# Gate projections ahead of the first input projection, and weight products and pooling re-placed in the first mixer

### Which function is being tuned?

```python
def reference(x, mem, ...):
    y = hybrid_mixer(x, ...)
    x = layer_norm(ALPHA * x + y, ln1_g, ln1_b)
    y = memory_cross_attention(x, mem, w_q, w_k, w_v, w_o)
    x = layer_norm(ALPHA * x + y, ln2_g, ln2_b)
    y = squared_relu_mlp(x, w1, w2)
    return layer_norm(ALPHA * x + y, ln3_g, ln3_b)

def hybrid_mixer(x, ...):          # x: 4 x 4096 x 2048, w_in: 2048 x 3072
    u_pool, u_lru, u_gate = split(x @ w_in, [1024, 1024, 1024])
    y_pool = multiscale_pool(u_pool, w_pool, b_pool, pool_scale)  # windows 2, 4, 8, 16; 4 maps 256 x 256
    h = rg_lru(causal_depthwise_conv(u_lru), w_a, w_x, lam)       # 8 heads of 128, scan over time
    return concatenate([y_pool, h * gelu(u_gate)]) @ w_out
```

### What does the change do?

All eight gate groups of pass 0 now stand ahead of projection 0. The 32 product blocks reach to step 22 (before: step 20), the pools stand in steps 16 to 20 (before: 16 to 22) and the maps in 20 to 22. Each pooled channel group of pass 0 writes one of seven mix buffers in turn (before: four). The two output weight blocks that take the place of the own tokens in RG wait for projection 23 besides the last pool. The small weights `w_a`, `w_x` and `w_pool` are laid out by partition ahead of the launch, and the first two are loaded behind the first projection weights; the own tokens are loaded one product block earlier.

```diff
--- before.py
+++ after.py
@@ -59,19 +59,17 @@
 
 
 FILL0 = {s: [] for s in range(24)}
-FILL0[0] = [("gate", 6)]
-FILL0[1] = [("gate", 7)]
-for _s, _i in ((3, 0), (4, 1), (5, 2), (6, 3), (7, 5), (8, 6), (9, 8), (10, 9), (11, 11), (12, 12), (13, 14), (14, 15),
-               (15, 17)):
-    FILL0[_s] = kvs(_i, {6: 5, 8: 8, 10: 11, 12: 14, 14: 17}.get(_s, _i + 1))
-FILL0[16] = kvs(18, 20) + [("pool", 0), ("pool", 1)]
-FILL0[17] = kvs(20, 23) + [("pool", 2)]
-FILL0[18] = kvs(23, 26) + [("pool", 3)]
-FILL0[19] = kvs(26, 29) + [("pool", 4), ("map", 0)]
-FILL0[20] = kvs(29, 32) + [("map", 1), ("pool", 5)]
-FILL0[21] = [("pool", 6)]
-FILL0[22] = [("map", 2), ("pool", 7)]
-FILL0[23] = [("map", 3)]
+for _s, _lo, _hi in ((3, 0, 1), (4, 1, 2), (5, 2, 3), (6, 3, 5), (7, 5, 6), (8, 6, 8), (9, 8, 9), (10, 9, 11), (11, 11, 12),
+                     (12, 12, 14), (13, 14, 15), (14, 15, 17), (15, 17, 18), (16, 18, 19), (17, 19, 20), (18, 20, 22),
+                     (19, 22, 24), (20, 24, 26), (21, 26, 29), (22, 29, 32)):
+    FILL0[_s] = kvs(_lo, _hi)
+FILL0[16] += [("pool", 0), ("pool", 1)]
+FILL0[17] += [("pool", 2), ("pool", 3)]
+FILL0[18] += [("pool", 4), ("pool", 5)]
+FILL0[19] += [("pool", 6)]
+FILL0[20] += [("map", 0), ("pool", 7), ("map", 1)]
+FILL0[21] += [("map", 2)]
+FILL0[22] += [("map", 3)]
 FILL1 = {0: [("gate", 2)], 1: [("gate", 3)], 2: [("gate", 4), ("gate", 5)], 3: [("gate", 6), ("gate", 7)],
          4: [("pool", 0), ("pool", 1)], 5: [("pool", 2), ("map", 0), ("pool", 3)],
          6: [("pool", 4), ("map", 1), ("pool", 5)], 7: [("pool", 6), ("map", 2), ("pool", 7), ("map", 3)]}
@@ -79,7 +77,7 @@
 
 def mixer_order(p):
 
-    order = [("gate", j) for j in range(6)] + [("proj", 0)] if p == 0 else [("proj", 24), ("gate", 0), ("gate", 1)]
+    order = [("gate", j) for j in range(8)] + [("proj", 0)] if p == 0 else [("proj", 24), ("gate", 0), ("gate", 1)]
     for s in range(NSTEP[p]):
         if s + 1 < NSTEP[p]:
             order.append(("proj", G0[p] + s + 1))
@@ -178,9 +176,9 @@
     pp_d = dram("pp", [128, NPP])
     lnp = dram("lnp", [6, 128, D])
     wall = dram("wall", [NWB, 128, 4096])
-    w_a = dram("w_a", [8, 128, 128])
-    w_x = dram("w_x", [8, 128, 128])
-    w_pool = dram("w_pool", [4, 256, 256])
+    w_a = dram("w_a", [128, 8 * 128])
+    w_x = dram("w_x", [128, 8 * 128])
+    w_pool = dram("w_pool", [128, 4 * 2 * 256])
     out_d = dram("out_tok", [TOK, D], kind="ExternalOutput")
     m_s = dram("m_s", [4, 128, 4096], BF16, kind="Internal")
     v_s = dram("v_s", [4, 128, 4096], BF16, kind="Internal")
@@ -248,8 +246,8 @@
             b = 6144 + (f % 2) * 2048 + n * 1024
             return AB[:, b:b + 1024]
 
-        def mix_at(p, mb):
-            b = 1024 * mb if p == 0 else 24576 + 1024 * mb
+        def mix_at(p, cc):
+            b = 1024 * (cc % 7) if p == 0 else 24576 + 1024 * (cc % 4)
             return (X if p == 0 else RG)[:, b:b + 1024]
 
         def bank(b):
@@ -325,7 +323,7 @@
                         else (u[0], _p, u[1] // 2) if u[0] in ("gate", "pool") else None)
                 if u == ("map", 0) and _p == 0:
                     H_LOW_ENDS = _pos
-                if u == ("pool", 7) and _p == 0:
+                if u == ("proj", 23):
                     D_ENDS = _pos
                 if name is not None:
                     if name not in LAST:
@@ -592,7 +590,7 @@
                     e.wait_ge(*d_wp.at("x"))
                 for h in range(2):
                     b = BANKS["map", p, 2 * g + h] = next_pair(a_pool, p, 2 * g + h)
-                    wide(b, lambda k: wp[:, g, k, h * 128:(h + 1) * 128], lambda k: mix_at(p, 2 * (g % 2) + k),
+                    wide(b, lambda k: wp[:, g, k, h * 128:(h + 1) * 128], lambda k: mix_at(p, 2 * g + k),
                          2).then_inc(*m_pool.up(p, 2 * g + h))
 
             def mixer(p):
@@ -1131,17 +1129,18 @@
                         *v_sum.up(p, cc, s))
                     cur = nxt
                     sh *= 2
-                mb = 2 * (g % 2) + h
                 e.wait_ge(*v_sum.at(p, cc, g))
-                if g >= 2:
-                    e.wait_ge(*m_pool.at(p, 2 * g - 3))
-                stt(mix_at(p, mb), cur(16, T), 1.0 / w, up(16, T), ALU.mult, ALU.subtract).then_inc(*v_mix.up(p, cc))
+                if p == 0 and cc == 7:
+                    e.wait_ge(*m_pool.at(0, 1))
+                if p == 1 and g >= 2:
+                    e.wait_ge(*m_pool.at(1, 2 * g - 3))
+                stt(mix_at(p, cc), cur(16, T), 1.0 / w, up(16, T), ALU.mult, ALU.subtract).then_inc(*v_mix.up(p, cc))
                 if p == 0:
                     tt(tmp16[:], cur(16, 16), pp[:, C_RC + 16 * g:C_RC + 16 * g + 16], ALU.mult).then_inc(
                         *v_sum.up("t", cc))
                     e.wait_ge(*v_sum.at("t", cc))
                     e.wait_ge(*v_mix.at(p, cc))
-                    tt(mix_at(p, mb)[:, 0:16], tmp16[:], up(16, 16), ALU.subtract).then_inc(*v_mix.up(p, cc))
+                    tt(mix_at(p, cc)[:, 0:16], tmp16[:], up(16, 16), ALU.subtract).then_inc(*v_mix.up(p, cc))
 
             def mixer(p):
                 for s in range(NSTEP[p]):
@@ -1276,9 +1275,9 @@
 
                 if name == ("lru", 0, 0):
                     load(RG[:, 16384:32768], xpk[0], d_x0, "x")
-                    load(wa[:], w_a.rearrange("h i j -> i h j"), d_wg, "a")
-                    load(wx[:], w_x.rearrange("h i j -> i h j"), d_wg, "x")
                 if name == ("lru", 0, 1):
+                    load(wa[:].rearrange("p h j -> p (h j)"), w_a, d_wg, "a")
+                    load(wx[:].rearrange("p h j -> p (h j)"), w_x, d_wg, "x")
                     e.memset(ident[:, :], 0.0).then_inc(*g_id.up("zero"))
                     e.wait_ge(*g_id.at("zero"))
                     e.affine_select(out=ident[:, :], in_=ident[:, :], pattern=[[-1, 128]], compare_op=ALU.not_equal,
@@ -1288,9 +1287,9 @@
                     e.wait_ge(*m_gin.at(0, 7))
                     load(X[:, :], xpk[1], d_x1, "x")
                 if name == ("kv", 8):
-                    load(wp[:], w_pool.rearrange("g (k p) n -> p g k n", p=128), d_wp, "x")
+                    load(wp[:].rearrange("p g k n -> p (g k n)"), w_pool, d_wp, "x")
                     load(xhb[:].rearrange("p k t -> p (k t)"), xhk, d_xh, "x")
-                if name in (("kv", 14), ("kv", 15), ("kv", 16), ("kv", 17)):
+                if name in (("kv", 13), ("kv", 14), ("kv", 15), ("kv", 16)):
                     q = next(own)
                     if q == 0:
                         e.wait_ge(*m_lru.at(11))
@@ -1308,6 +1307,7 @@
                         e.wait_ge(*d_stg[f % 2].at(FOLDS[f]))
                 before = BEFORE[name]
                 if before == "D":
+                    e.wait_ge(*m_lru.at(23))
                     e.wait_ge(*m_pu.at(0, 7))
                 elif before is not None:
                     e.wait_ge(*last_group(before))
@@ -1457,7 +1457,9 @@
     pp[:, C_PSCALE:C_PSCALE + 8] = cols(inputs["pool_scale"][0], 8)
     lnp = np.stack([f(inputs[n][0]) for n in ("ln1_g", "ln1_b", "ln2_g", "ln2_b", "ln3_g", "ln3_b")])
     shared = {
-        "wall": wall, "w_a": f(inputs["w_a"][0]), "w_x": f(inputs["w_x"][0]), "w_pool": f(inputs["w_pool"][0]),
+        "wall": wall, "w_a": rows(f(inputs["w_a"][0]).reshape(1024, 128), 8, 128),
+        "w_x": rows(f(inputs["w_x"][0]).reshape(1024, 128), 8, 128),
+        "w_pool": rows(f(inputs["w_pool"][0]).reshape(1024, 256), 8, 256),
         "lnp": np.ascontiguousarray(np.broadcast_to(lnp[:, None, :], (6, 128, D))),
     }
     in_maps = []
```

### What did one profiled run look like?

One profiled execution on the slowest core, in us unless ns is written; L12 is line 12 of the kernel. 1 busy time (PEld: TensorE's weight loads), 2 busy tenths in 40 slices (PEclk: granted clock), 3 DMA queues, 4 the chain that ended last, 5 costly groups with the idle time before them and its releaser, 6 DMA issues.

```text
span 3069.6 us, 35441 instructions; the slowest of 8 cores (3052.6 to 3069.6 us)
## 1 busy us (share of the span) xinstructions
PE 2884.5 (94%) x14144; PEld 1355.8 (44%) x14144; DVE 1076.2 (35%) x1334; ACT 867.1 (28%) x1067; POOL 174.6 (6%) x265
## 2 busy tenths in 40 slices
PE   5599897999899999999999997998999999999997
PEld 2256453444444444444444443444444444444443
DVE  0467557585601001001016766658301001011025
ACT  1468555153430120120220363143420210210213
POOL 1000000000000000000000000000000000000005
PEclk9799998999999999999999998999999999999998
DMA  9699998522353442534446734323354433534432
GB/s 157 104 164 171 175 165 165 165 83 56 77 102 69 83 83 56 95 69 79 83 85 149 153 71 136 96 94 72 74 91 83 83 72 67 95 69 80 80 61 110
DMA packets 48801, 308.62 MB, mean 101 GB/s; under 512 B 7040, under 2 KB 8320, under 8 KB 14464
## 3 DMA queue, kind: packets, MB, share of 16 engines
q0 software_dynamic: 37680, 251.74, 45.0%
q1 hardware_dynamic: 10960, 54.61, 4.7%
HBM read 516.11 MB, written 25.17 MB: 176 GB/s over the span
## 4 chain that ended last, share of the span: by engine, by line
PE 86%; DVE 5%; DMA 4%; issue 2%; ACT 1%; another core or an unknown queue 1%; POOL 0%; POOLq 0%; DVEq 0%; ACTq 0%
PE pd L626 36%; PE pd L746 29%; PE pd L468 13%; PE pd L709 3%; DMA RG<-wall 3%; DVE A L1033 2%; PE pd L517 2%; PE pd L676 2%; DMA X<-xpk 1%; PE pd L535 1%; PE pd L530 1%; DVE A L1036 1%; PE pd L641 1%; PE pd L552 1%
## 5 line engine op out<-in xcount | busy, mean ns | idle before, releaser
L626 PE MATMUL pd<-RG,H 128*128 128x512 bf16 x5440 | 1184.2, 380 | 13.5 <-DVE A L1033 12.9
L746 PE MATMUL pd<-X,RG 128*128 128x512 bf16 x4096 | 891.8, 381 | 13.1 <-ACT X L805 13.1
L626 PEld LDWEIGHTS pd<-RG,H 128*128 128x128 bf16 x5440 | 532.4, 98 | 657.0 <-issue 23.5
L746 PEld LDWEIGHTS pd<-X,RG 128*128 128x128 bf16 x4096 | 401.6, 98 | 498.2 <-issue 20.2
L1036 DVE TENSOR_TENSOR A<-A,pd 128x512 f32<-128x512 f32 x192 | 131.8, 686 | 1094.0 <-PE pd L626 1094.0
L805 ACT ACTIVATE pd<-pd 128x1024 f32<-128x1024 f32 (+1 forms) x152 | 132.9, 874 | 1251.4 <-PE pd L746 1251.4
L1033 DVE SCALAR_TENSOR_TENSOR A<-A,pd 128x512 f32<-128x512 f32 x192 | 130.8, 681 | 422.0 <-PE pd L626 399.3
L1264 POOL DMA_DIRECT2D RG<-wall x198 | 105.1, 534 | 2420.3 <-PE pd L626 1059.8
L468 PE MATMUL pd<-X,RG 128*128 128x512 bf16 x960 | 211.9, 382 | 21.7 <-DMA X<-xpk 21.7
L805 ACT ACTIVATE H<-pd 128x1024 bf16<-128x1024 f32 (+2 forms) x184 | 167.7, 912 | 54.6 <-PE pd L468 37.3
L468 PEld LDWEIGHTS pd<-X,RG 128*128 128x128 bf16 x960 | 94.3, 98 | 136.9 <-issue 25.0
(11 more groups left out here) (99 smaller groups left out, 1455.0 us busy)
## 6 DMA issues: line engine op xcount, KB each, us to landing
RG<-wall POOLq DMA_DIRECT2D x190, 1024.0 KB, 9.2
A<-xtok SPq DMA_DIRECT2D x16, 1024.0 KB, 9.6
RG<-lnp SPq DMA_DIRECT2D x12, 1024.0 KB, 7.0
H<-wall POOLq DMA_DIRECT2D x10, 1024.0 KB, 31.0
X<-xk POOLq DMA_DIRECT2D x8, 1024.0 KB, 19.0
RG<-m_s POOLq DMA_DIRECT2D x8, 1024.0 KB, 9.1
RG<-v_s POOLq DMA_DIRECT2D x8, 1024.0 KB, 6.0
out_tok<-A SPq DMA_DIRECT2D x8, 1024.0 KB, 5.2
```

Of the source, the lines that this page charges most:

```text
L626: ins = e.matmul(bank(b), lhsT=lhs(n), rhs=w[:, k * 512:(k + 1) * 512], start=(n == 0), stop=(n == nk_each * len(blocks) - 1))
L746: ins = e.matmul(bank(b), lhsT=s[:, k * 256 + o:k * 256 + o + 128], rhs=Xv[:, k, half * 512:(half + 1) * 512], start=(k == 0), stop=(k == ...
```

### How fast was the old version?

| | before |
|---|---|
| median of 3 runs | 3073.97 us |
| profiled execution, its time | 3071.29 us |
| profiled execution, span | 3069.6 us |
| TensorE matmul busy | 2884.5 us (94%) |
| VectorE busy | 1076.2 us (35%) |
| ScalarE busy | 867.1 us (28%) |
| TensorE busy in the first 550 us | 442.9 us |

### What was predicted before the run?

In the first token mixer, it took early input arrival and, at the end, VectorE to bound TensorE. Terms of 29 + 13 - 5 = 37 us gave 3037 us, range 3022 to 3054.

### Did it help?

The kernel now needs 0.69% less time.

The changed kernel takes 3051.66 us (median) against 3073.97 us, a ratio of 0.9931 with a 95% interval of 0.9908 to 0.9953. The medians differ by 22.3 us, but they count slow executions too, in which the cores of a die have a lower granted clock (0.81 against 0.98 in the changed kernel): without these the kernel before takes 3072.09 us and the changed one 3051.33, 20.8 us less, on the chip of the last two experiments the kernel before takes 3066.44 instead of 3069.31, and the ratios leave them out. The forecast was 3037 us, in a range of 3022 to 3054.

What follows compares the result with a forecast made beforehand.

Steps and rivals of the forecast that it cites:

- projection 4 starts about 29 us earlier: First token mixer: second X load queues without a gap, lands near 130 us instead of 159.2; projection 4 gains 29 us.
- 8 to 12 us of queue go with the small weights: Early transfer queue: gate weights landing 7.9 us apart would take about 2 us each by partition, saving 8 to 12 us.
- The range of 98 to 108 for the end of the queue: Before the second X load: earlier transfers end at 98 to 108 us, then the load takes 24 to 29.5 more.
- that lead should hold: After projection 4: the same work and the same bytes follow, so the 29 us lead stays.
- the 13.4 us wait for sums should go: Near the mixer's end: pools done by step 20, product blocks behind them, so TensorE's wait for pooling sums goes, 13 us.
- less 5 us for crowding: Mixer's last 20 us: late blocks hold slots, output weights and token rows crowd, last two scans run back to back; 5 us.
- The strongest way to a slower kernel: Mixer's middle: full-rate transfers make the lead be waited away, late output weights add 8 us, giving 3082 us; no own chance.

Runs made afterwards that it cites:

- the last two experiments: Changed kernel with one product block left in step 22, 3039.20 us; changed kernel with the small weights' old layout, 3050.89 us; both against 3069.31.
- two other variants of the changed kernel: Changed kernel with token rows of x held back until the fourth output weight block landed, 3053.53 us; with product blocks back in steps 16 to 20, 3050.06 us.

### Why was the prediction right in direction and too large in size?

**The main cause of the gain: the second load into X, which projection 4 waits for, leaves 48 us earlier.** It has to wait for the last gate projection. With all eight ahead of the first input projection it was issued at 81.65 us instead of 129.70 and landed at 130.9 instead of 159.2, and the transfer engines, which had moved 1 GB/s from 108 to 129 us, moved 159 GB/s in that stretch. With this reordering alone the kernel took 3054.38 us against 3072.80, a ratio of 0.9937, where the whole change has 0.9931. Before the change TensorE waited 20.3 us for X on the mean of the cores. An earlier landing alone could have saved no more than that; the rest of the 25.3 us at projection 4 needs the two gate projections in TensorE's idle time before projection 0 as well, and the two effects can't be had apart, as the load waits for these projections.

**Step "projection 4 starts about 29 us earlier": right in mechanism, a little large.** On the mean of the cores it starts 25.3 us earlier (130.7 against 156.0). The 29 came from the rows of one core, the slowest, on which the kernel before started it at 159.5 and the changed one at 130.8; in the kernel before the cores lie between 152.4 and 159.6.

**Step "8 to 12 us of queue go with the small weights": mis-sized.** On the core that was read, the two loads landed 7.9 us apart; on the mean of the cores it was 4.8, and it is 2.8 now. The memory input behind them landed at 105.4 us instead of 106.7, on average, so the queue gained 1.3 us; with the old layout alone put back it landed 3.3 us later than in a kernel with the new layout on the same chip, and projection 4 started 2.7 us later. The old layout reads rows of 512 bytes (128 numbers of 4), the new one rows of 4 KB. The Trainium skill, "Perfetto Trace Analysis", section DMA Optimizations, says that transfers under 2 KB carry much overhead each; the direction agrees with 4.8 to 2.8 us, but it was worth little here. The place of the small weights, which the prediction gave no term, moved projection 0: with them still ahead of the first projection weights, beside the reordering, it started at 97.1 us instead of 90.1. The range of 98 to 108 for the end of the queue was wide enough to hide the error.

**Step "that lead should hold" through the middle: failed by 5 us.** From projection 4 to product block 18, the first one behind projection 16, the changed kernel needs 196.0 us against 191.2. The own tokens had been moved one block ahead in a queue that runs at its full rate; with them put back the stretch took 191.1 us, where two other variants of the changed kernel on the same chip took 196.9 and 197.1. The prediction called the bytes the same and did not look at their order.

**Step "the 13.4 us wait for sums should go" less 5 us for crowding: the wait went, its time did not.** This is the largest miss: plus 8 was forecast, plus 2 measured (from block 18 to the output projection 190.0 us before, 188.0 after). The wait for VectorE, 17.0 us in that stretch, was replaced by 17.4 us of waits for transfers. The prediction had named the late product blocks, rightly, but charged 5 us for them. They are loaded ahead of the output weights and hold slots: GpSimd waited 15.5 and 12.4 us for slots, with 26 GB/s moved from 440 to 450 us, and then the last product block landed at 488.57 us and the four output weight blocks behind it, the fourth at 517.95. TensorE stood 15.5 us for it. With those blocks back by step 20 the wait for weights was gone and VectorE cost 17.2 us again, although the pools were already done. So placing the pools earlier does not remove VectorE's work, it only lets TensorE wait for it elsewhere: VectorE and ScalarE need about 13 us for a step without sums, in which TensorE has 11.2 us of work or less, and VectorE was busy for 11.75 of them. With one late block instead of three the two waits were 8.0 and 6.6 us, and the stretch took 180.3 us, against 187.7 on the same chip with three (and the small weights in the old layout). The token rows of x, which the prediction blamed as well, had no part: held back until the weights had landed, they left the wait at 15.5 us on the mean of the cores. The Trainium skill, "DMA: Bandwidth & Descriptors", section Issuing engines are not separate DMA queues, has all transfers interleave on the same 16 engines, whichever engine started them. No run here shows these rows doing so: the one of 1 MB that was issued in that time, at 500.40 us, landed at 535.72, after the weight blocks issued before it.

**The sum.** Forecast 29 + 13 - 5 = 37 us; measured 25.3 - 4.8 + 2.0 = 22.5 us at the output projection and the same 22.5 at the start of pass 1. The times give 20.8 to 22.3 us. After that the cores of the changed kernel give back 5.6 us on average in pass 1, whose code is the same (mean end 3044.8 against 3061.7; on the slowest core 3049.8 against 3069.6). The prediction had no term for it. It is no accident of one execution: from the start of pass 1 to the end, the mean of the cores is 1372.6 us before, 1374.2 with the reordering alone, and 1378.1 to 1378.8 in the changed kernel and in all five others built on it. What part of the change brings it was not tried and stays open. The time lies within the stated range, but 2.3 us from its upper end: the width of the range covered the miss, not the sum. The strongest way to a slower kernel, that the lead is waited away in the middle, was real, at a sixth of its assumed size.

### What carries over to other kernels?

Look for the stretch in which the transfer engines move nothing although the engine that issues their loads stands waiting with more to issue, and ask which matmul frees the buffer: putting that matmul earlier gave nearly all of the gain here (a ratio of 0.9937, where the whole change has 0.9931). Where filler work hides the pace of another engine, it also holds buffers and queue places; count both. As the Trainium skill says in "Perfetto Trace Analysis", section Optimization Strategy, "Sometimes, kernels have multiple regimes, where the most-contended engine changes over time", and interleaving them can help: here all filler late and all filler early came out alike (188.0 and 186.7 us for the stretch up to the output projection), and the middle took 180.3, 7.4 us less than with three late blocks on the same chip. Before a wait of a few us is put into a sum, read it on all cores.

### What did the runs show that was not expected?

- Three orders of the tail ended alike, with a different engine waited for in each: 23.5, 22.5 and 21.1 us of waits, for VectorE, for transfers, and for VectorE. A wait that vanished from the list was no sign of time gained.
- Early in the changed kernel two bounds fall together: TensorE waited 4.26 us for VectorE's cast and 2.75 us for ScalarE just ahead of projection 4, which then started at 131.13 us, 0.2 us after X had landed. On the other cores the wait for X there was 0.4 to 3.2 us, so an earlier landing alone would bring 3 us at most.
- The cores of one execution differ by up to 10.7 us at the same mark (531.4 to 542.1 us in the kernel before) and still end within 17 us of one another.
- Of the 5.6 us that pass 1 loses, 2.4 lie behind the last matmul: from there to the end the kernel before and the one with the reordering alone need 20.7 us on every core, the changed one and all built on it 23.1. About 30 us before the end, on every core of these six kernels and on none of the other two kernels, one addition on VectorE takes 3.3 us instead of 1.2, while one on GpSimd runs:

```profile
3018.47 1.23 DVE L1034 TENSOR_TENSOR A<-A,RG 128x1024 f32<-128x1024 f32 x1 [1.25 <-ACT A L803]
3019.84 2.35 POOL L1319 TENSOR_TENSOR A<-A,RG 128x1024 f32<-128x1024 f32 x1 [1.61 <-DVE A L1034]
3019.95 3.32 DVE L1034 TENSOR_TENSOR A<-A,RG 128x1024 f32<-128x1024 f32 x1 [0.26 <-issue]
```

That the two are connected is a reading of their times; no run tried it.
- A wait also costs clock. Four stretches of the changed kernel (busy us and instructions of TensorE, its weight loads, VectorE, ScalarE and GpSimd, then TensorE's granted clock, the DMA share and GB/s):

```profile
505.00:510.00 5.00, 0.00 (x0) 0.00 (x0) 1.23 (x1) 4.91 (x5) 0.00 (x0) 0.66 1.01 182
510.00:515.00 5.00, 0.00 (x0) 0.00 (x0) 4.25 (x5) 4.97 (x6) 0.00 (x0) 0.50 1.02 170
...
520.00:530.00 10.00, 10.00 (x39) 4.12 (x38) 3.76 (x4) 0.00 (x0) 0.00 (x0) 0.82 1.03 197
530.00:540.00 10.00, 10.00 (x48) 4.54 (x47) 0.00 (x0) 0.00 (x0) 0.00 (x0) 1.00 0.99 294
```

While TensorE idled, its granted clock fell to 0.50, the lower level of 1.2 GHz, and the output projection began at that level: from 520 to 530 us it did 39 matmuls, at a mean granted clock of 0.82, where the next 10 us have 48.
